# Router loads issued early, experts chosen by replacing maxima, first gather ahead of the pass count, last expert's output added onto sums already in rows

### What does this kernel compute?

```python
D_MODEL = 1024; N_EXPERTS = 32; TOP_K = 4; D_FF = 1024      # everything in float32

xp = merge_out(xp, o_g, o_d, o_m, gates, w_branch[l], w_out[l])
xp = xp + moe(rms_norm(xp, norm_ffn[l]), w_router[l], b_router[l], w_gate_up[l], ...)
y_prompt = rms_norm(xp, norm_final)                          # the sample group alike

def moe(h, w_router, b_router, w_gu, b_gu, w_dn, b_dn):
    logits = x @ w_router + b_router
    top_val, top_e = lax.top_k(logits, TOP_K)
    probs = jax.nn.softmax(top_val, axis=-1)
    ...                                                      # tokens sorted by expert, in blocks
    gu = xe @ w_gu[e] + b_gu[e]
    gate, up = jnp.split(gu, 2, axis=-1)
    gate = jnp.minimum(gate, SWIGLU_LIMIT)
    up = jnp.clip(up, -SWIGLU_LIMIT, SWIGLU_LIMIT)
    glu = gate * jax.nn.sigmoid(SWIGLU_ALPHA * gate)
    yb = ((up + 1.0) * glu) @ w_dn[e] + b_dn[e]
    ...                                                      # y[token] += yb * prob
```

### What does the change do?

GpSimd issues the six `moe_small` loads in the middle of its work on the state update, after five stores have landed, instead of after all seven. Each token's four experts come from `match_replace` of the four largest logits and one comparison, instead of a comparison with the fourth largest, a count and three scans for ties. The counts are summed with the ranks in wider matmuls. The first choice and gather come ahead of the pass count's computation and its load into a TensorE register. At the end the sums are turned to rows by matmuls with the identity that leave them in PSUM, placed inside the last expert's down projection, and the last expert's output is accumulated on them there; VectorE's last add is gone. Two small square roots on ScalarE are added ahead of the two places where a square root follows.

```diff
@@ GpSimd, at hp == 1 of the state update @@
+                    pool.wait_ge(S("pool_stored"), 16 * 5)
+                    pool.wait_ge(*after("sS_scaled", 4))
+                    pool.dma_start(brt, b_router[0].partition_broadcast(P)).then_inc(S("moe_small"), 16)
+                    pool.dma_start(wr, w_router[0].rearrange("(k p) n -> p k n", p=P)).then_inc(S("moe_small"), 16)
+                    for r in range(4):
+                        pool.dma_start(bdn[r * NE:(r + 1) * NE, :], b_down[0, :, r * 256:(r + 1) * 256]).then_inc(S("moe_small"), 16)
             pool.wait_ge(S("sS_ready"), 4)
...
+            pool.sem_inc(S("before_ready"), 1)
             pool.wait_ge(*after("og_ready", 4))
             pool.wait_ge(S("pool_stored"), 16 * 7)
-            (the same six loads)
@@ ScalarE @@
                 act.wait_ge(S("x1_ready"), m + 1)
                 if m >= 2:
                     act.wait_ge(S("ss_step"), m - 1)
+                if m == KD - 1:
+                    link(act.activation(ssq[:, 7:8], ssq[:, 6:7], ACT.Sqrt))
                 signal(act.activation(sq[:, m % 2, :], acc[:, m, :], ACT.Square), "sq_ready")
...
                 act_out(v0 + (NE - 1))
+                link(act.activation(ssq[:, 7:8], ssq[:, 6:7], ACT.Sqrt))
                 y_out(v0 + (NE - 1))
@@ TensorE @@
             mm(bank[4][:, 0:2 * NE], before[:, :], sel[:, 0:2, :], True, False, skip_group_check=True)
-            mm(bank[4][:, NE:3 * NE], ones[:, :], sel[:, 0:1, :].to_broadcast([P, 2, NE]), False, False, skip_group_check=True)
-            mm(bank[4][:, 2 * NE:3 * NE], ones[:, :], sel[:, 1, :], False, False, skip_group_check=True)
+            mm(bank[4][:, NE:4 * NE], ones[:, :], sel[:, 0:1, :].to_broadcast([P, 3, NE]), False, False, skip_group_check=True)
+            mm(bank[4][:, 2 * NE:4 * NE], ones[:, :], sel[:, 1:2, :].to_broadcast([P, 2, NE]), False, False, skip_group_check=True)
             mm(bank[4][:, 2 * NE:3 * NE], before[0:NS, :], sel[0:NS, 2, :], False, True, skip_group_check=True)
-            mm(bank[4][0:1, 3 * NE:4 * NE], ones[:, 0:1], sel[:, 0, :], False, False, skip_group_check=True)
-            mm(bank[4][0:1, 3 * NE:4 * NE], ones[:, 0:1], sel[:, 1, :], False, False, skip_group_check=True)
...
-            pe.wait_ge(*after("passes_known", 1))
-            passes = pe.value_load(npass[0:1, 0:1], min_val=1, max_val=MAX_PASSES)
+            passes = pe.alloc_register("pe_passes")
+            pe.reg_mov(passes, 1)
...
                 gather(g0)
+                pe.wait_ge(*after("passes_known", 1))
+                passes_now = pe.value_load(npass[0:1, 0:1], min_val=1, max_val=MAX_PASSES)
+                pe.reg_mov(passes, passes_now)
                 transpose_tokens(g0)
...
                 for k in range(KD):
+                    if k == 4 and sums_to_rows:
+                        sums_to_rows()
...
+                def sums_to_rows():
+                    pe.wait_ge(S("y_added"), last_v * 4 + 5)
+                    for j, (c0, w) in enumerate(TOK):
+                        for m in range(KD):
+                            mm(bank_pair[(1, 0, 3)[j]][0:w, m * P:(m + 1) * P], acc[:, m, c0:c0 + w], ident[:, :], m % 4 == 0, False,
+                               skip_group_check=True)
+                down(last_v, 1, pe.snap(q * (NE // 2) + NE // 2), sums_to_rows)
...
-            (spread of the last output in 8 matmuls, four adds on VectorE, 24 transposes of acc)
+            for j, (c0, w) in enumerate(TOK):
                 for hf in range(2):
+                    last = mm(bank_pair[(1, 0, 3)[j]][0:w, hf * HALF:(hf + 1) * HALF], SwT[half_rows[hf], c0:c0 + w], yx[half_rows[hf], :],
+                              False, True, skip_group_check=True)
                 last.then_inc(S("yT_ps"), 1)
@@ VectorE @@
-            link(ve.tensor_tensor(eq, logit, every(top3[:, :, 3:4]), ALU.is_equal))
-            link(ve.tensor_tensor(sel, logit, every(top3[:, :, 3:4]), ALU.is_gt))
-            link(ve.reduce_sum(need[:, :, 0:1], sel, AX))
-            link(ve.tensor_scalar(need[:, :, 1:2], need[:, :, 0:1], -1.0, float(TOPK), ALU.mult, ALU.add))
+            ve.wait_ge(*after("lsub_ready", 1))
+            link(ve.memset(top3[:, :, TOPK:8], -TAKEN))
             for j in range(3):
-                link(ve.tensor_tensor_scan(cum[:, j, :], ones[:, 0:NE], eq[:, j, :], 0.0, ALU.mult, ALU.add))
-            link(ve.tensor_tensor(cum, cum, every(need[:, :, 1:2]), ALU.is_le))
-            link(ve.tensor_tensor(eq, eq, cum, ALU.mult))
-            signal(ve.tensor_tensor(sel, sel, eq, ALU.add), "sel_ready")
+                link(ve.match_replace(rest[:, j, :], top3[:, j, :], logit[:, j, :], TAKEN))
+            signal(ve.tensor_tensor(sel, logit, rest, ALU.is_gt), "sel_ready")
...
             link(ve.tensor_scalar(slotcol[:, :, 0:NE], slotcol[:, :, 0:NE], -1.0, None, ALU.add))
+            first_choice()
             link(ve.reduce_max(cntf[0:1, 0:1], bank[4][0:1, 3 * NE:4 * NE], AX))
...
-            choice(0)
-            choice_ready(0)
...
-            last_v = ve.snap(passes * NE)
-            add_outputs(last_v)
```

More of the change, by code:

```diff
@@ L100 @@
         ("queries_cleared", 2), ("iscore_masked", 2), ("ibias_masked", 2), ("spread_cleared", 1), ("iota_ready", 1),
-        ("sS_scaled", 4), ("vnx_ready", 4),
+        ("sS_scaled", 4), ("vnx_ready", 4), ("before_ready", 1),
     ],
@@ L1087, in _ @@
                 act.wait_ge(S("yT_ps"), j + 1)
-                link(act.activation(sqs2[0:w, :], bank_pair[(1, 0, 2)[j]][0:w, :], ACT.Square, accum_out=ssq[0:w, j:j + 1]))
+                link(act.activation(sqs2[0:w, :], bank_pair[(1, 0, 3)[j]][0:w, :], ACT.Square, accum_out=ssq[0:w, j:j + 1]))
                 signal(act.activation(rinv[0:w, j:j + 1], ssq[0:w, j:j + 1], ACT.Sqrt, bias=eps[0:w, :], scale=1.0 / D), "root3_ready")
@@ L1746, in _ @@
                 last.then_inc(S("UT_ps"), 1)
+            pe.wait_ge(*after("before_ready", 1))
             pe.wait_ge(*after("sel_ready", 1))
@@ L1823, in transpose_choice, with down @@
                 last.then_inc(S("SwT_ps"), 1)
-            def down(v, home, turns):
+            def down(v, home, turns, sums_to_rows=None):
                 pe.wait_ge(S("actT_ready"), v + 1)
@@ L1887, in _ @@
                 pe.wait_ge(S("y_added"), last_v * 4 + 4)
-                down(last_v, 1, pe.snap(q * (NE // 2) + NE // 2))
+                def sums_to_rows():
[5 more added lines that the diff above has]
+                down(last_v, 1, pe.snap(q * (NE // 2) + NE // 2), sums_to_rows)
                 transpose_choice(last_v)
-            last_v = pe.snap(passes * NE)
+            last_v = pe.snap(passes_now * NE)
             pe.wait_ge(S("yx_ready"), last_v + 1)
             pe.wait_ge(S("SwT_ready"), last_v + 1)
-            for c in range(4):
-                if c == 3:
-                    pe.wait_ge(S("y_added"), last_v * 4 + 2)
+            for j, (c0, w) in enumerate(TOK):
                 for hf in range(2):
[L1897 to L1904, removed]
+                    last = mm(bank_pair[(1, 0, 3)[j]][0:w, hf * HALF:(hf + 1) * HALF], SwT[half_rows[hf], c0:c0 + w], yx[half_rows[hf], :],
+                              False, True, skip_group_check=True)
                 last.then_inc(S("yT_ps"), 1)
@@ L2408, in every @@
                 return bc(ap, P, 3, NE)
[L2410 to L2416, removed]
@@ L2417, in _ @@
-            link(ve.tensor_tensor(eq, logit, every(top3[:, :, 3:4]), ALU.is_equal))
-            link(ve.tensor_tensor(sel, logit, every(top3[:, :, 3:4]), ALU.is_gt))
-            link(ve.reduce_sum(need[:, :, 0:1], sel, AX))
-            link(ve.tensor_scalar(need[:, :, 1:2], need[:, :, 0:1], -1.0, float(TOPK), ALU.mult, ALU.add))
-            for j in range(3):
-                link(ve.tensor_tensor_scan(cum[:, j, :], ones[:, 0:NE], eq[:, j, :], 0.0, ALU.mult, ALU.add))
-            link(ve.tensor_tensor(cum, cum, every(need[:, :, 1:2]), ALU.is_le))
@@ L2460, in choice_ready, with first_choice @@
                 ve.sem_inc(S("Sg_ready"), 1)
+            def first_choice():
+                choice(0)
+                choice_ready(0)
+            for j, (c0, w) in enumerate(TOK):
+                link(ve.scalar_tensor_tensor(out=logit[0:w, j, :], in0=bank[5][0:w, j * NE:(j + 1) * NE], scalar=rinv[0:w, j:j + 1],
+                                             in1=brt[0:w, :], op0=ALU.mult, op1=ALU.add))
+            for j in range(3):
+                link(ve.max(top3[:, j, :], logit[:, j, :]))
@@ new lines, in _ @@
+            gt, rest = rt[:, 0:3, :], rt2[:, 0:3, :]
+            signal(ve.tensor_tensor(gt, logit, every(top3[:, :, 0:1]), ALU.subtract), "lsub_ready")
+            ve.wait_ge(*after("lsub_ready", 1))
+            link(ve.memset(top3[:, :, TOPK:8], -TAKEN))
+            for j in range(3):
+                link(ve.match_replace(rest[:, j, :], top3[:, j, :], logit[:, j, :], TAKEN))
+            signal(ve.tensor_tensor(sel, logit, rest, ALU.is_gt), "sel_ready")
```

(20 more changed lines are left out.)

### What did one profiled run look like?

One profiled execution on the slowest core, in us unless ns is written; L12 is line 12 of the kernel. 1 busy time (PEld: TensorE's weight loads), 2 busy tenths in 40 slices (PEclk: granted clock), 3 DMA queues, 4 the chain that ended last, 5 costly groups with the idle time before them and its releaser, 6 DMA issues.

```text
span 1561.0 us, 23928 instructions
## 1 busy us (share of the span) xinstructions
PE 1477.4 (95%) x8804; PEld 726.7 (47%) x8804; DVE 523.0 (34%) x1134; ACT 248.3 (16%) x531; POOL 138.7 (9%) x247
## 2 busy tenths in 40 slices
PE   6999999999999798999999999999999999999997
PEld 5666766676887582333333333333333333333333
DVE  1196866523543222222222222221212222222223
ACT  3123554301012021011010010011001011001002
POOL 5200441320311200000000000000000000000000
PEclk9999999999999997999999999999999999999999
DMA  9544554564123647999999999999999999999994
GB/s 277 178 170 160 159 163 144 188 159 139 56 77 129 189 190 305 364 418 417 416 418 419 415 418 419 417 417 419 418 415 421 416 418 419 417 417 419 418 415 160
DMA packets 113485, 483.70 MB, mean 310 GB/s; under 512 B 16037, under 2 KB 20749, under 8 KB 80648
## 3 DMA queue, kind: packets, MB, share of 16 engines
q1 hardware_dynamic: 97744, 450.58, 72.2%
q0 software_dynamic: 9664, 27.24, 5.9%
q10 hardware_dynamic: 6016, 5.07, 1.1%
HBM read 478.86 MB, written 4.08 MB: 309 GB/s over the span
## 4 chain that ended last, share of the span: by engine, by line
PE 60%; DMA 19%; SPq 13%; DVE 3%; issue 2%; ACT 1%; POOL 0%; ACTq 0%; DVEq 0%; POOLq 0%
PE bank L1096 56%; DMA arena<-in_w_gate_up_dram 15%; SPq L497 6%; SPq L480 5%; PE bank L1099 4%; DMA arena<-in_w_down_dram 3%; SPq L486 1%; DVE arena L2078 1%; DMA out_dram<-arena 1%; DMA arena<-in_b_down_dram 0%; DVE arena L2070 0%; DMA arena<-in_x_sample_dram 0%; DVE arena L2548 0%; ACT arena L749 0%; DVE arena L2498 0%
## 5 line engine op out<-in xcount | busy, mean ns | idle before, releaser
L1096 PE MATMUL bank<-arena 128*64 128x512 f32 (+11 forms) x7574 | 1352.4, 457 | 61.0 <-DMA arena<-in_w_gate_up_dram 28.0
L1096 PEld LDWEIGHTS bank<-arena 128*64 128x64 f32 (+7 forms) x7574 | 618.8, 151 | 701.5 <-issue 511.9
L2498 DVE TENSOR_TENSOR arena<-arena,bank 128x528 f32<-128x528 f32 x132 | 84.1, 699 | 329.3 <-PE bank L1096 329.3
L1099 PEld LDWEIGHTS bank<-ident,arena 128*128 128x128 f32 (+5 forms) x784 | 86.2, 140 | 111.2 <-issue 92.9
L1099 PE MATMUL bank<-ident,arena 128*128 128x128 f32 (+5 forms) x784 | 125.4, 282 | 11.3 <-POOLq L588 5.8
L1051 ACT ACTIVATE arena<-bank 128x512 f32<-128x512 f32 x33 | 19.7, 597 | 600.0 <-PE bank L1096 600.0
L2484 DVE TENSOR_SCALAR arena<-bank 128x512 f32<-128x512 f32 x32 | 22.1, 692 | 198.2 <-PE bank L1096 198.2
L2479 DVE COPY arena<-bank 128x264 f32<-128x264 f32 x32 | 13.9, 433 | 158.2 <-PE bank L1099 158.2
L1068 ACT ACTIVATE arena<-bank 128x512 f32<-128x512 f32 x32 | 19.1, 598 | 194.8 <-PE bank L1096 194.8
L642 POOL DMA_DIRECT2D arena<-in_cache_k_dram x64 | 34.5, 540 | 51.3 <-issue 50.1
L1096 PE MATMUL bank<-arena,ones 1*64 1x512 f32 (+2 forms) x266 | 36.4, 601 | 0.0
(11 more groups left out here) (334 smaller groups left out, 589.1 us busy)
## 6 DMA issues: line engine op xcount, KB each, us to landing
arena<-in_w_gate_up_dram SPq DMA_DIRECT2D x256, 1024.0 KB, 19.8
arena<-in_w_down_dram SPq DMA_DIRECT2D x128, 1024.0 KB, 23.4
arena<-in_w_in_dram SPq DMA_DIRECT2D x12, 2048.0 KB, 9.2
arena<-in_cache_k_dram POOLq DMA_DIRECT2D x64, 128.0 KB, 2.4
arena<-in_cache_v_dram POOLq DMA_DIRECT2D x40, 128.0 KB, 2.8
arena<-in_w_mem_kv_dram SPq DMA_DIRECT2D x2, 2048.0 KB, 8.1
arena<-in_cache_mem_k_dram POOLq DMA_DIRECT2D x8, 512.0 KB, 6.5
arena<-in_w_branch_dram SPq DMA_DIRECT2D x2, 2048.0 KB, 9.1
```

The source lines that it names most:

```text
L1096: return pe.matmul(out, lhsT, rhs, start=start, stop=stop, **kw)
L1099: return pe.transpose(out, in_, ident[0:m, 0:m])
L2498: ve.tensor_tensor(at, at, both(SPREAD_AT[c]), ALU.add).then_inc(S("y_added"), 1)
```

### How fast was the old version?

| what | value |
|---|---|
| time, median of 3 | 1561.8 us |
| profiled execution, its own time | 1562.65 us |
| its span | 1561.0 us, mean granted TensorE clock 0.986 |
| TensorE busy | 1477.4 us (95%) |
| VectorE, ScalarE, GpSimd busy | 523.0, 248.3, 138.7 us |
| 540 to 560 us | TensorE busy 14.59 us, granted clock 0.74, 283 GB/s |
| 580 to 600 us | TensorE busy 14.30 us, granted clock 0.62, 279 GB/s |
| 600 to 620 us | TensorE busy 18.92 us, granted clock 0.96, 331 GB/s |
| 900 to 1500 us | TensorE busy 571.07 us, granted clock 1.00, DMA share 1.02, 418 GB/s |
| 1530 to 1561 us | TensorE busy 20.16 us, granted clock 0.94, 96 GB/s |

### Did it help?

The edit saved 1.1% of the run time.

The changed kernel takes 1544.33 us (median of 4 runs, 1542.17 to 1544.81) against 1562.05 us before (median of 4, 1561.68 to 1562.85): 17.7 us less, a ratio of 0.9887 with a 95% interval of 0.9872 to 0.9902. The direction and the largest term held; the gain was half as large again as the sum.

A forecast was written before the change was run, and what follows sets the result against it. TensorE was taken to bound the router and DMA the experts, whose stream moves with an earlier start. Router -9.4, choice -3.2, early square root +0.4 and end +0.7 sum to -11.5 us: 1550.3 us, range 1546.5 to 1554.

The forecast's parts named there:

- The direction: Whole kernel: faster by over 0.2% at 0.95, within 0.2% at 0.03, slower at 0.02.
- the largest term: Router: loads issued some 25 us earlier remove TensorE's 7.0 us wait and 2.4 us of slow clock, 9.4 us gained.
- the sum: Whole kernel: -9.4 - 3.2 + 0.4 + 0.7 = -11.5 us.
- GpSimd would be free in time: State update: the awaited stores are small, so GpSimd should be free again before its next product is due.
- the experts pass the gain on: Experts: DMA bounds them, but the full ring waits for TensorE, so an earlier start moves the whole stream; no gain swallowed.
- the gather's clock: First gather: expected still at the lower clock (5.58 us); at the full clock another 3 to 4 us would go.
- The choice of experts: From logits' difference to gather: selection 1.3 us, counting 0.4, choice ahead of pass count 0.95, register load 0.6; together 3.2 us gained.
- the narrower counting: Counting between the choice and the gather: narrower counting gives 0.4 us.
- the order and the register: Ahead of the gather: choice before the pass count gains 0.95 us, register load behind the gather 0.6 us.
- The early square root in the router: Router: it stands behind the last column group's wait, so its table load may land on the path; 0.4 us lost.
- The end: Last down projection: identity matmuls cost 5.4 us; rows ready 3.4 us sooner, 1.28 us table load hidden; net 0.7 us lost.
- The slow case: Late stores make GpSimd's loads delay the state products by 10 us, identity matmuls cost 9 us, not 5.4: about 1566 us.

### Why the prediction had the direction right and the size too small

**The main cause is the early loads, and they were forecast well.** The kernel loads the router weights, its bias and b_down by six small transfers that GpSimd issues. TensorE stood 7.03 us in the router for b_down's load and then ran 22 pieces in 6.92 us that otherwise take 4.54. Forecast were 9.4 us for both; the step went from 76.77 to 67.29 us, 9.48 less. The loads alone, put into the kernel before, gave 10.7 us of the 17.7 (1550.34 against 1561.01 us), and the changed kernel with nothing but the loads put back took 1555.21 us. The loads were issued at 501.5 us instead of 535.0, 31 us sooner once the earlier start of the stage is taken off, where 25 were assumed. The claim that GpSimd would be free in time held too: after its loads it still waited 7.72 us.

**That the experts pass the gain on held.** DMA bounds them (share 1.02, 418 GB/s before and after from 900 to 1500 us), but their length is 940.95 us before and 939.97 after, so all that came earlier at their start came earlier at their end. The weights' ring was full ahead of them, as the prediction had it: from 570 to 575 us of the kernel before the DMA engines moved nothing.

**The step that failed is the gather's clock.** The prediction kept the first gather (the matmul that brings an expert's tokens together) at the lower clock, for no reason that it gave, and had the full clock only as an aside worth 3 to 4 us. It had in hand that TensorE's stop ahead of the gather would shrink, since it counted 0.95 us for the first choice ahead of the pass count and 0.6 for the register load behind the gather, and did not ask what a shorter stop does to the clock. The stop shrank from 1.89 to 0.59 us, the gather went from 5.58 to 2.94 us, and the way from the gather to the first projection from 8.17 to 5.08: 3.1 us that were not in the sum. With the pass count put first again and all else as changed, the stop was 1.97 us, the gather 4.41 us and the time 1549.56 us. With eight matmuls in that same stop whose result nobody reads, the gather took 2.94 us and the time was 1545.90 us. The loads have no part in it: with them late the gather still took 2.94 us, with them alone 5.58. The Trainium skill says on the page TensorE: Matmul & The Clock Gate, section What's actually happening, that the gate between 1.2 and 2.4 GHz follows how busy TensorE has lately been; the filled stop agrees with it.

In the kernel before, the clock had fallen one step sooner: it was 1.00 until 584 us and 0.50 from 586, and TensorE had stood 2.33 us there ahead of the rank matmuls, which count each token's place in its expert. That first stop is not what decides the gather. With the loads alone moved it was 0.72 us and the ranks ran at the full clock, and the gather, after 1.90 us of stop, took 5.58 us all the same.

**The 3.1 us are the largest part of what the sum lacked.** The two profiled executions lie 18.4 us apart, 6.9 more than the forecast 11.5. Besides the gather these are 2.4 us ahead of the change, 1.0 in the experts and 0.7 at the early square root in the router, less 0.5 lost at the end; 0.2 are in the router and the choice.

**What the experts gained depends on the clock of their first projection.** The clock fell again at the start of that projection in the first profile of the changed kernel and not in the second, behind the same stops of 0.70 and 0.78 us: its first 82 pieces took 17.54 and 16.15 us, and the experts 939.97 and 938.88 us. Over all eight profiles the three with 16.1 to 16.2 us have experts of 938.9 to 939.0 us, and the five with 17.5 to 18.0 us have 940.0 to 941.0.

**The lead before the change acts was in no sum.** The profiled execution was 2.41 us ahead before anything that the diff touches. In a second profile of the same kernel the lead was 0.75 us, so 1.7 us of it are a matter of the execution. They go with the clock around 400 us (1.00 from 400 to 405 us in the first profile, 0.73 in the second, 0.66 before). The rest may not be. The other four kernels with the loads early lead by 0.74 to 1.11 us, and the one with the loads late again by none (-0.01). It goes with the input's arrival: the first square of the kernel starts at 8.91 us before and at 9.03 with the loads late again, but at 7.93 to 8.29 in all six profiles with the loads early. Why it arrives sooner is not shown.

**The choice of experts came out at 3.4 us for 3.2 forecast, but not as forecast.** The new selection is 1.3 us shorter (2.87 to 1.56 us), as said. Of that 0.8 us were lost, since TensorE was still transposing at the lower clock when the choice was done: 24 transposes took 4.48 us, and 2.84 before. That clock fell while TensorE was busy all the time, after matmuls of 32 columns and one column and at the start of the transposes. It did so in all six profiles with the loads early (4.48 to 4.51 us) and in neither of the two with the loads late (2.84 us): it is a price of the early loads, or of the router that no longer stands still, and no run parts the two. The Trainium skill says on the page TensorE: Matmul & The Clock Gate, section Part 4: PE-mode transpose, that transposes do not count as busy in the same way for the gate. That alone does not account for it here, as the same transposes kept the full clock with the loads late (1.00 from 580 to 582 us in the kernel before).

What was lost there came back in the ranks, which took 1.37 us instead of 2.59, but not by the narrower counting for which the prediction had 0.4 us. With the loads alone moved, the old counting took 1.55 us at the full clock: 1.0 us is the clock and 0.2 the counting. The way to the gather took 1.07 us instead of 2.67, where 1.55 were forecast for the order and the register.

**The early square root in the router was charged the wrong way.** 0.4 us of loss was forecast, for fear that the load of its function table into ScalarE would stand behind the wait for the last column group. The load ran at 561.14 us, ahead of that wait, which ended at 565.63: the step got 0.26 us shorter.

**The end costs 1.2 us where 0.7 were forecast.** The identity matmuls take 5.7 us (5.4 forecast), the shorter way behind the down projection gives 3.3 and the hidden table load 1.26. With the old way of adding and transposing put back, and the square root left early, the stretch from the last down projection to the end was 20.70 us instead of 23.18. Turning the sums to rows inside the projection is a loss of 2.5 us by these profiles, and the hidden table load makes up for half of it; the times (1542.26 and 1544.33 us) lie the same way but do not part the two kernels. The Trainium skill, page FP8 and Floating Point Precision, section TensorE Precision Notes, puts float32 products at four passes through the array. The trace counts pieces and not passes: here 24 identity matmuls of 128x128 make 48 pieces and take 5.68 us, where 24 transposes of the same size make 24 pieces and took 2.84.

**The slow case was summed wrongly.** Its 10 us of delay and 3.6 us for dearer identity matmuls, put onto the forecast of 1550.3 us, give 1563.9 us and not 1566. Neither came about: GpSimd's next product was not delayed, and the identity matmuls took 5.7 us.

What stays open: why the clock falls in the transposes when the loads are early, why it falls at the first projection in one execution and not in another, and why the input arrives sooner.

### What carries over to other kernels?

A wait of TensorE can cost its own length plus slow pieces behind it: 7.0 us of wait for six small loads were worth 9.5 us. When a change shortens a stop of TensorE ahead of a long matmul group, forecast the group at both clocks; here a stop of 0.6 instead of 1.9 us went with a gather of 2.9 instead of 5.6 us, and matmuls whose result nobody reads, put into the stop, kept the clock up as well. Work moved from behind the last projection into a stage that TensorE bounds is not hidden: count it in full against the way that it shortens.

### What did the runs show of the hardware?

- A gather that followed a stop of 1.9 to 2.0 us ran wholly or in part at the lower clock (5.58, 5.58 and 4.41 us); after stops of 0.3 to 0.6 us or a filled one it ran at the full clock (2.94 us, five profiles).
- The length of the stop is not the whole of it. After stops of 0.70 and 0.78 us ahead of the first projection the clock fell in three profiles (82 pieces in 17.5 to 17.8 us) and stayed up in three (16.1 to 16.2 us), and the changed kernel did the one and the other.
- The clock can also fall while TensorE is busy without a break: 4.00 of 4.00 us busy from 568 to 572 us, granted clock 0.59.
- A table load of ScalarE was started before the wait of the instruction that it served: at 561.14 us for a square root that could start at 565.63. It took 1.28 us.
- Replacing the eight maxima of 32 columns took VectorE 0.09 us to load the values and 0.17 to 0.18 us to replace.
